# Two blocks of a triangular inversion in one product, X kept in PSUM

## The chip, the cores and the metric

One core of a Trainium2 chip. The metric is the device time of one execution in microseconds (us), as the median of several runs. TensorE works beside VectorE, ScalarE, GpSimd and the DMA queues; they are ordered by semaphores that the kernel sets by hand.

## The reference, cut to what matters

A two-layer encoder trunk over 512 positions of width 1024. A layer is a half-step SwiGLU, a mixer, and a second half-step SwiGLU. The mixer projects the normed input and runs eight DeltaNet heads of width 128 beside a convolution branch. Of a head this matters:

```
q, k, v = silu(conv4(h @ w_in))                      # taps over four positions
m   = (k*beta @ k.T) * decay_strict                  # strictly lower triangular, per chunk
u,w = solve_triangular(I + m, [v*beta, k*beta*exp(gc)])
v_new = u - w @ S ;  o = (q*exp(gc)) @ S + attn @ v_new ;  S = S*exp(g_last) + kd.T @ v_new
```

The kernel works in four chunks of 128 positions and inverts I + m once for each chunk.

## The kernel before, in words

Everything is float32. A dense product is three products of rounded parts (w_hi and w_lo with the high and the low part of the input), of 512 columns each. A dense unit is one block of 128 output columns: 8 k-tiles x 3 = 24 such matmuls. A head has six units (q, k, v, the output gate, and two for the convolution branch), cut into 72 halves, "H", of two matmuls each.

A round of the function head (one on each engine) does the dense work of the next head, rd, and the DeltaNet work of this head, rn. PE_ORDER (lines 87 to 92) is TensorE's order written out by hand: H and the names of DeltaNet steps. There are eight rounds with DeltaNet work a layer, 16 in all; in the last of a layer the dense units are gate columns (rd is None), and in the first of a layer the tail of a head before is missing (before=False).

The inversion: NT holds minus m, transposed, masked by the decay. XT starts as the identity with the 2x2 blocks filled in (x2T, line 1386); x2t transposes it, and X2 copies it to X in SBUF. Then six levels double the block size. A level forms y = NT x X for all four chunks (four 128x128 products into bank 1), ScalarE copies it out (Y), TensorE forms xy = XT x Y (bank 2), and VectorE copies under a mask those elements of bank 2 that belong to this level's new blocks into X (line 1347; into XT at the last level, whose product is taken the other way round). Four transposes xt give the next XT by way of ScalarE. After the last level vn0 uses XT, and the chain over the four chunks (p, vn, os) follows.

Each engine goes through its own list in order. These are the places that the steps below touch:

- VectorE, lines 1322 to 1325 and 1342 to 1348: behind the mask copy of level n it works off behind[n]. "c" is the convolution input, (0, j), (1, j), (2, j) are tap j of the short convolutions of q, k, v of the next head (conv_tap, line 1178), "t" is a tap of the 31-tap convolution, "oF", "ohi", "olo" are the tail of the head before. The first tap, j = 0, waits for ScalarE's q_tap, k_tap or v_tap (line 1182). Ahead of level 0 stand the v product (vT), two late taps, attnT and two more late taps.
- ScalarE, lines 899 to 979: its list has level(lv), dense_steps(t) (it takes unit t from PSUM; for q, k, v a raw copy and one scaled tap, lines 874 and 880), and hi(c) (w_hi of weight slot c, and with residue the negative of the raw weights into w_lo; GpSimd then has a DMA add the raw weights onto it, line 1570).
- GpSimd, lines 1619 to 1631: square_sum, rk (a power), mean_root (a power; waits for VectorE's vE), deci (the decay under a mask, 128x512), lo(c0 + 3), qd (128x512).
- TensorE's tail steps are so (column sums of attn) and fb (a spread).

Of the kernel before, what the change touches and what calls it, by code (L numbers as in the profile page):

```python
# [114 lines left out]
def trunk(nc, x, ffn1_norm, ffn1_w_gate, ffn1_w_up, ffn1_w_down, mix_norm, w_in, qkv_conv_w, a_log,  # L115
# [1581 lines left out]
```

## Time and profile before

| | us |
|---|---|
| runs | 2908.36, 2915.28, 2915.95; median 2915.28 |
| the profiled execution | 2912.12, span 2910.3 |
| busy in the span | PE 2835.3, VectorE 1661.6, ScalarE 1103.3, GpSimd 335.4 |

The page has matmul records whose durations overlap: the engine is pipelined, so the distance between two starts, not the duration, is what an instruction takes from it. An fp32 128x128 product leaves two records, a transpose and a dense matmul one. "[0.31 <-DVE XT L1386]" says that the engine sat idle 0.31 us ahead of the row, until VectorE's instruction of line 1386 was done. "x4" means four instructions merged into one row.

### The profile page before, as it was taken

The numbers are of one execution on the slowest core, as the hardware profiler recorded it, in microseconds if no ns is written. First come the engines' busy times: TensorE is split into PE (matmuls) and PEld (weight loads), VectorE is DVE, ScalarE is ACT, GpSimd is POOL, SyncE is SP. The second block draws the span as 40 slices with busy tenths as digits, with TensorE's granted clock in tenths as the row PEclk, the third lists the DMA queues.
The fourth block names the chain that finished last, engine by engine and source line by source line (L and its number), as shares of the span: only waits on it lengthen the run. The fifth ranks groups of instructions, "written<-read, shape, count | busy, mean of one in ns | idle before, by whom it ended". The sixth has DMA issues, their size and how long they took to land.

```text
span 2910.3 us, 37509 instructions
## 1 busy us (share of the span) xinstructions
PE 2835.3 (97%) x13920; PEld 2365.2 (81%) x13920; DVE 1661.6 (57%) x2465; ACT 1103.3 (38%) x1650; POOL 335.4 (12%) x292
## 2 busy tenths in 40 slices
PE   7999989999999999999999999899999999999999
PEld 6888867888887888888888888688888878888887
DVE  5554346888887345554345543578788853555432
ACT  3322245555554233332322223455465532333221
POOL 1000021211222010000000001211121310200001
PEclk8999999999999999999999999999999999999999
DMA  4333386786664533333333335768867554233332
GB/s 142 101 94 96 90 126 108 108 111 118 112 117 74 110 94 94 94 102 94 96 95 100 94 92 100 128 105 105 120 108 115 116 75 105 87 100 95 94 97 68
DMA packets 479201, 296.80 MB, mean 102 GB/s; under 512 B 12181, under 2 KB 462869, under 8 KB 479093
## 3 DMA queue, kind: packets, MB, share of 16 engines
q1 hardware_dynamic: 462964, 236.63, 38.3%
q0 software_dynamic: 16128, 58.73, 10.5%
q8 instruction: 68, 1.11, 0.2%
q14 instruction: 41, 0.33, 0.0%
HBM read 234.51 MB, written 2.10 MB: 81 GB/s over the span
## 4 chain that ended last, share of the span: by engine, by line
PE 84%; DVE 5%; ACT 5%; DMA 3%; issue 2%; POOL 1%; SPq 0%; POOLq 0%; DVEq 0%; ACTq 0%
PE bank L428 82%; PE bank L565 2%; DMA w_lo<-raw 1%; DMA raw<-in_w_in 1%; DVE cacc L1274 1%; ACT w_hi L781 1%; ACT w_lo L783 1%; ACT NT L926 1%; ACT kd L932 0%; DVE w_lo L1048 0%; DMA prow<-in_qkv_conv_w 0%; DVE XT L1386 0%; DVE mg_lo L1512 0%; ACT thv L922 0%; DVE g_lo L1064 0%
## 5 line engine op out<-in xcount | busy, mean ns | idle before, releaser
L781 ACT ACTIVATE w_hi<-raw 128x1024 fp32r<-128x1024 f32 x448 | 472.3, 1057 | 635.1 <-PE bank L428 614.7
L1048 DVE TENSOR_TENSOR w_lo<-raw,w_hi 128x1024 fp32r<-128x1024 f32 x336 | 412.9, 1229 | 507.6 <-ACT w_hi L781 507.6
L428 PE MATMUL bank<-h_hi,w_hi 128*128 128x512 f32 x1504 | 591.0, 393 | 13.2 <-DVE h_lo L1073 6.0
L428 PE MATMUL bank<-h_lo,w_hi 128*128 128x512 f32 x1504 | 588.5, 391 | 0.0
L428 PE MATMUL bank<-h_hi,w_lo 128*128 128x512 f32 x1504 | 588.4, 391 | 0.0
L1274 DVE SCALAR_TENSOR_TENSOR cacc<-c_raw,ncol,cacc 128x512 f32<-128x512 f32 x464 | 381.1, 821 | 7.8
L428 PE MATMUL bank<-g_lo,w_hi 128*128 128x512 f32 x928 | 380.9, 410 | 0.0
L428 PE MATMUL bank<-g_hi,w_lo 128*128 128x512 f32 x928 | 379.8, 409 | 0.0
L428 PE MATMUL bank<-g_hi,w_hi 128*128 128x512 f32 x928 | 376.5, 406 | 0.0
L428 PEld LDWEIGHTS bank<-h_hi,w_hi 128*128 128x128 f32 x1504 | 284.3, 189 | 74.7 <-issue 10.8
L428 PEld LDWEIGHTS bank<-h_hi,w_lo 128*128 128x128 f32 x1504 | 284.2, 189 | 59.8
L428 PEld LDWEIGHTS bank<-h_lo,w_hi 128*128 128x128 f32 x1504 | 284.5, 189 | 58.8
L428 PE MATMUL bank<-act_hi,w_hi 128*128 128x512 f32 x704 | 274.0, 389 | 0.0
L428 PE MATMUL bank<-act_hi,w_lo 128*128 128x512 f32 x704 | 273.9, 389 | 0.0
L428 PE MATMUL bank<-act_lo,w_hi 128*128 128x512 f32 x704 | 273.9, 389 | 0.0
L809 ACT ACTIVATE hf<-hf 128x512 f32<-128x512 f32 x88 | 55.6, 632 | 450.2 <-DVE hf L1101 450.2
L1578 POOL TENSOR_TENSOR ssq<-ssq,sqb 128x512 f32<-128x512 f32 x42 | 54.2, 1290 | 1418.5 <-ACT sqb L791 1418.5
L428 PEld LDWEIGHTS bank<-g_lo,w_hi 128*128 128x128 f32 x928 | 176.9, 191 | 27.5
L428 PEld LDWEIGHTS bank<-g_hi,w_hi 128*128 128x128 f32 x928 | 176.3, 190 | 27.3
L428 PEld LDWEIGHTS bank<-g_hi,w_lo 128*128 128x128 f32 x928 | 176.6, 190 | 25.8
L1570 POOL DMA_DIRECT2D w_lo<-raw x112 | 97.5, 871 | 598.6 <-ACT w_lo L783 593.6
L428 PEld LDWEIGHTS bank<-act_lo,w_hi 128*128 128x128 f32 x704 | 132.1, 188 | 27.5
(245 smaller groups left out, 3713.2 us busy)
## 6 DMA issues: line engine op xcount, KB each, us to landing
raw<-in_w_in SPq DMA_DIRECT2D x128, 512.0 KB, 8.7
w_lo<-raw POOLq DMA_DIRECT2D x112, 512.0 KB, 7.0
raw<-in_ffn_w_gate SPq DMA_DIRECT2D x88, 512.0 KB, 3.8
raw<-in_ffn_w_up SPq DMA_DIRECT2D x88, 512.0 KB, 3.8
raw<-in_ffn_w_down SPq DMA_DIRECT2D x64, 512.0 KB, 3.9
raw<-in_ffn_w_down SPq DMA_DIRECT2D x32, 384.0 KB, 3.4
raw<-in_w_a_out SPq DMA_DIRECT2D x16, 512.0 KB, 5.1
raw<-in_w_b_out SPq DMA_DIRECT2D x16, 512.0 KB, 4.1
```

Source lines behind the costliest of these rows:

```text
L428: return nc.tensor.matmul(o, a, b, start=start, stop=stop, **kw)
L565: m = nc.tensor.transpose(o[:, c * P:c * P + P], a[:, c * P:c * P + P], ident)
L781: nc.scalar.activation(w_hi[c % SLOTS][:, :], raw[c % SLOTS][:, :], ACT.Copy).then_inc(hi_done, 1)
L783: nc.scalar.activation(w_lo[c % SLOTS][:, :], raw[c % SLOTS][:, :], ACT.Copy, scale=-1.0).then_inc(neg_done, 1)
L809: nc.scalar.activation(sg_f[c // 2][:, :], sg_f[c // 2][:, :], ACT.Silu).then_inc(silu_done, 1)
L926: a = nc.scalar.activation(NT[:, c * P:c * P + P], bank[1][:, c * P:c * P + P], ACT.Square, accum_out=ksum[:, c:c + 1])
L1048: tt(w_lo[c % SLOTS][:, :], raw[c % SLOTS][:, :], w_hi[c % SLOTS][:, :].bitcast(F32), ALU.subtract).then_inc(lo_v, 1)
L1274: stt(out=dst, in0=src, scalar=ncol[:, j:j + 1], in1=cacc[:, :], op0=ALU.mult, op1=ALU.add).then_inc(taps, 1)
L1570: pool.dma_start(out=w_lo[c % SLOTS][:, :].bitcast(F32), in_=raw[c % SLOTS][:, :], accum_op=ALU.add).then_inc(lo_g[c % SLOTS], 16)
L1578: tt(ssq[:, :], ssq[:, :], sqb[m % 2][:, :], ALU.add).then_inc(sums, 1)
```

## The change

- Only the odd columns of NT (the odd one of each pair of blocks) and the odd and even halves of X are used. GpSimd packs the odd column blocks of NT for each level into 256 columns of a free tile (n0 to n5 in Y, dec and thv). ScalarE packs X from PSUM into two halves of 256 columns: odd (XO) and even (XE).
- A level is now two transposes of XO (xt, into bank 2), two products y of packed NT with XE (two chunks share one 128x128 product, into bank 1), a ScalarE copy XT of 256 columns, a VectorE product of y with a mask of block pairs into YD (yd), and two products xy that are added to the even blocks of X where it stands, in bank 0 of PSUM.
- After level 5 ScalarE copies X out whole (XF), four transposes xtf follow, and ScalarE copies those (XTF); vn0 waits for that.
- TensorE's order: levels 1 to 4 have six H each in place of seven, the others stand around xtf and vn0. VectorE's first mask product stands where its first mask copy stood; two taps are put behind level 5.
- ScalarE's order: dense_steps(0), (1), (2) stand behind halves(1), (3), (5), and halves(n) waits for xy of level n - 1. vs and the negatives move as well. A round without DeltaNet work has a function of its own, first_head, with the old order.
- GpSimd's order: deci waits for so and stands ahead of mean_root, n0 and n1 behind it, n2 to n5 behind qd and vT.

```diff
 LEVELS = 6
-I_LASTT = I_LV + LEVELS
-N_CONST = I_LASTT + 1
+N_CONST = I_LV + LEVELS
...
 s = 2 << lv
-mats.append(((r // s) % 2 == 1) & (c // s == r // s - 1))
-    mats.append(mats[-1].T)
+mats.append(r // s == c // s)
     return np.ascontiguousarray(np.stack(mats, 1).astype(np.float32))
...
-PE_ORDER = "H H gr H H kt kk H kq H so H H x2t vt H H y0 fb H H xy0".split()
+PE_ORDER = "H H gr H H kt kk H kq H so H H x2t vt H H xt0 y0 fb H H xy0".split()
 for _l in range(1, LEVELS):
-    PE_ORDER += f"H H H H xt{_l - 1} y{_l} H H H xy{_l}".split()
-PE_ORDER += "H H vn0 H H os0".split()
+    PE_ORDER += ("H H H " if _l < LEVELS - 1 else "H H H H ").split() + f"xt{_l} y{_l} H H H xy{_l}".split()
+PE_ORDER += "H H H xtf H H H vn0 H H os0".split()
 for _c in range(1, NC):
     PE_ORDER += f"H H p{_c} H H vn{_c} H H H os{_c}".split()
...
 DVE_STEPS = ["hs", "kT", "dmin", "qT", "skE", "rden", "bnk2", "neg", "NT", "x2T", "vT", "attnT"]
-DVE_STEPS += [f"x{_l}" for _l in range(LEVELS)]
+DVE_STEPS += [f"yd{_l}" for _l in range(LEVELS)]
 DVE_STEPS += ["vn0", "s0"]
 for _c in range(1, NC):
-ACT_STEPS = ["thk", "thq", "XTI", "thv", "ksq", "decT", "eg", "kd", "sgc", "X2", "Y0", "vs"]
-for _l in range(1, LEVELS):
-    ACT_STEPS += [f"XT{_l - 1}", f"Y{_l}"]
-ACT_STEPS += ["qsq"]
-POOL_STEPS = ["rk", "deci", "qd"]
+ACT_STEPS = ["thk", "thq", "XTI", "thv", "ksq", "decT", "eg", "kd", "sgc"]
+for _l in range(LEVELS):
+    ACT_STEPS += [f"XO{_l}", f"XE{_l}", f"XT{_l}"]
+ACT_STEPS += ["vs", "XF", "XTF", "qsq"]
+POOL_STEPS = ["rk", "deci", "n0", "n1", "qd"] + [f"n{_l}" for _l in range(2, LEVELS)]
 ACT_DENSE = ["q_raw", "q_tap", "k_raw", "k_tap", "v_raw", "v_tap", "g_th", "val", "gt_th"]
 DVE_DENSE = ["dcol", "q1", "q2", "q3", "k1", "k2", "k3", "v1", "v2", "v3"]
...
 hb = [*hf, *sqb]
+YD = sb("YD", [2 * P])
 arena = place[0]
...
+def alternate(t, lv, odd):
+    return t[:, :].rearrange("p (b t s) -> p b t s", t=2, s=2 << lv)[:, :, odd, :]
+def packed(t, at, lv):
+    return t[:, at * 2 * P:at * 2 * P + 2 * P].rearrange("p (b s) -> p b s", s=2 << lv)
+NO = [(t, i) for t in (Y, dec, thv) for i in range(2)]
 def whole(col):
...
                 ac("eg")
-                turn(bank[0], XT, name)
+                for c in range(NC):
+                    t = slice(c * P, c * P + P)
+                    m = mm(bank[0][:, t], XT[:, t], ident, start=(c == 0), stop=(c == NC - 1), is_transpose=True)
+                m.then_inc(*pe_dn.step(name))
             elif name[0] == "y":
                 lv = int(name[1:])
-                ac("X2")
-                ac("kd")
-                if lv:
-                    ve(f"x{lv - 1}")
-                each(bank[1], NT, X, name)
+                ac(f"XE{lv}")
+                pe.wait_ge(po_dn.sem, po_dn.after(rn, f"n{lv}"))
+                t, at = NO[lv]
+                for q in range(2):
+                    m = mm(bank[1][:, q * P:q * P + P], t[:, (at * 2 + q) * P:(at * 2 + q + 1) * P], X[:, (2 + q) * P:(3 + q) * P])
+                m.then_inc(*pe_dn.step(name))
             elif name[:2] == "xy":
                 pass
+            elif name == "xtf":
+                ve("attnT")
+                ac("XF")
+                turn(bank[3], X, name)
             elif name[:2] == "xt":
-                ve("attnT")
-                ve(f"x{name[2:]}")
-                turn(bank[3], X, name)
+                ac(f"XO{name[2:]}")
+                for q in range(2):
+                    m = nc.tensor.transpose(bank[2][:, q * P:q * P + P], X[:, q * P:q * P + P], ident)
+                m.then_inc(*pe_dn.step(name))
             elif name[:2] == "vn":
                 c = int(name[2:])
                 else:
-                    ve(f"x{LEVELS - 1}")
+                    ac("XTF")
                 mm(bank[1][:, 0:P], XT[:, c * P:c * P + P], (R[:, :] if c else vs[:, 0:P])).then_inc(*pe_dn.step(name))
             elif name[:2] == "os":
...
         def xy(lv, rn):
-            pe.wait_ge(ac_dn.sem, ac_dn.after(rn, f"Y{lv}"))
-            if lv < LEVELS - 1:
-                each(bank[2], XT, Y, f"xy{lv}")
-            else:
-                each(bank[2], Y, XT, f"xy{lv}")
+            pe.wait_ge(ac_dn.sem, ac_dn.after(rn, f"XT{lv}"))
+            pe.wait_ge(ve_dn.sem, ve_dn.after(rn, f"yd{lv}"))
+            even = alternate(bank[0], lv, 0)
+            nb = P // (2 << lv)
+            for q in range(2):
+                m = mm(even[:, q * nb:q * nb + nb, :], XT[:, q * P:q * P + P], YD[:, q * P:q * P + P].rearrange("p (b s) -> p b s", s=2 << lv),
+                       start=False, stop=True, skip_group_check=True)
+            m.then_inc(*pe_dn.step(f"xy{lv}"))
         def run_stage(name, rn):
...
         if residue:
-            nc.scalar.activation(w_lo[c % SLOTS][:, :], raw[c % SLOTS][:, :], ACT.Copy, scale=-1.0).then_inc(neg_done, 1)
+            negative(c)
+    def negative(c):
+        nc.scalar.activation(w_lo[c % SLOTS][:, :], raw[c % SLOTS][:, :], ACT.Copy, scale=-1.0).then_inc(neg_done, 1)
     def square_x(rn, m, upd):
...
+        def silu_halves(rd):
+            act.wait_ge(pe_dn.sem, pe_dn.after(rd - 1, "xtf"))
+            act.wait_ge(ve_ds.sem, ve_ds.after(rd, "k3"))
+            nc.scalar.activation(Y[:, :], ka[:, :], ACT.Tanh).then_inc(*ac_dn.step("thk"))
+            nc.scalar.activation(X[:, :], qa[:, :], ACT.Tanh).then_inc(*ac_dn.step("thq"))
         def head(dense, rn):
...
-            def level(lv):
-                if lv:
-                    pe_(f"xt{lv - 1}")
-                    nc.scalar.activation(XT[:, :], bank[3][:, :], ACT.Copy).then_inc(*ac_dn.step(f"XT{lv - 1}"))
-                pe_(f"y{lv}")
-                nc.scalar.activation(Y[:, :], bank[1][:, :], ACT.Copy).then_inc(*ac_dn.step(f"Y{lv}"))
...
+            def halves(lv):
+                pe_(f"xy{lv - 1}" if lv else "x2t")
+                nc.scalar.activation(packed(X, 0, lv), alternate(bank[0], lv, 1), ACT.Copy).then_inc(*ac_dn.step(f"XO{lv}"))
+                nc.scalar.activation(packed(X, 1, lv), alternate(bank[0], lv, 0), ACT.Copy).then_inc(*ac_dn.step(f"XE{lv}"))
+            def turned(lv):
+                pe_(f"xt{lv}")
+                nc.scalar.activation(XT[:, 0:2 * P], bank[2][:, 0:2 * P], ACT.Copy).then_inc(*ac_dn.step(f"XT{lv}"))
+            def squares(*ms):
+                if gates:
+                    for m in ms:
+                        c_square(m)
...
+            halves(0)
+            turned(0)
+            halves(1)
             dense_steps(0, *dense)
...
+            turned(1)
+            hi(Rd, c0 + 4)
+            halves(2)
+            turned(2)
+            negative(c0 + 4)
+            halves(3)
+            squares(0, 1)
+            dense_steps(1, *dense)
+            turned(3)
+            hi(Rd, c0 + 5)
+            halves(4)
+            turned(4)
+            negative(c0 + 5)
+            halves(5)
+            squares(2, 3)
+            dense_steps(2, *dense)
+            turned(5)
+            hi(Rd, c0 + 6)
+            act.wait_ge(po_dn.sem, po_dn.after(rn, "rk"))
+            pe_("vt")
...
+            pe_(f"xy{LEVELS - 1}")
+            nc.scalar.activation(X[:, :], bank[0][:, :], ACT.Copy).then_inc(*ac_dn.step("XF"))
+            pe_("xtf")
+            nc.scalar.activation(XT[:, :], bank[3][:, :], ACT.Copy).then_inc(*ac_dn.step("XTF"))
+            negative(c0 + 6)
+            squares(4, 5)
+            dense_steps(3, *dense)
+            hi(Rd, c0 + 7, residue=True)
+            squares(6)
+            dense_steps(4, *dense)
+            hi(Rd, c0 + 8, residue=not gates)
+            nc.scalar.activation(NT[:, :], qT[:, :], ACT.Square, scale=float(np.sqrt(P * EPS))).then_inc(*ac_dn.step("qsq"))
+            squares(KT - 1)
             if not gates:
...
+                silu_halves(rd)
             dense_steps(5, *dense)
...
+            pe_("os3")
+            nc.scalar.activation(attn[:, :], bank[4][:, :], ACT.Square, scale=float(np.sqrt(1.0 / P))).then_inc(*ac_tl.step("osq"))
             hi(Rd, c0 + 9, residue=not gates)
...
                       ("t", (1, 0), "t", (1, 1), "t", (1, 2)), ("t", "t", "t", "t", "t", "t"),
-                      ((2, 0), "t", (2, 1), "t", (2, 2), "t"), ()]
+                      ((2, 0), "t", (2, 1), "t", (2, 2), "t"), ("t", "t")]
             def put(items):
...
                 if dn:
-                    pe_(f"xy{lv}")
-                    t, at = (X, I_LV + lv) if lv < LEVELS - 1 else (XT, I_LASTT)
-                    dve.sem_inc(xy_seen, 1)
-                    nc.vector.copy_predicated(chunked(t), where(at), chunked(bank[2])).then_inc(*ve_dn.step(f"x{lv}"))
+                    pe_(f"y{lv}")
+                    tt(YD[:, :].rearrange("p (q c) -> p q c", q=2), bank[1][:, 0:2 * P].rearrange("p (q c) -> p q c", q=2),
+                       cst[:, I_LV + lv:I_LV + lv + 1, :].broadcast_to([P, 2, P]), ALU.mult).then_inc(*ve_dn.step(f"yd{lv}"))
                 put(behind[lv])
...
             if rn is not None:
+                def odd_columns(lv):
+                    nc.gpsimd.tensor_copy(packed(*NO[lv], lv), alternate(NT, lv, 1)).then_inc(*po_dn.step(f"n{lv}"))
                 if before:
                     square_sum(rn - 1)
                 tt(sm[:, 3, :], sm[:, 0, :], pw[:, 1, :], ALU.pow).then_inc(*po_dn.step("rk"))
+                ac("decT")
+                if before:
+                    pool.wait_ge(pe_tl.sem, pe_tl.after(rn - 1, "so"))
+                tt(chunked(attn), chunked(dec), each_chunk(I_INCL), ALU.mult).then_inc(*po_dn.step("deci"))
+                ve("NT")
+                odd_columns(0)
+                odd_columns(1)
                 if before:
                     mean_root(rn - 1)
-                ac("decT")
-                tt(chunked(attn), chunked(dec), each_chunk(I_INCL), ALU.mult).then_inc(*po_dn.step("deci"))
                 lo(Rd, G, c0 + 3)
                 ac("eg")
                 tt(qd[:, :], qd[:, :], qT[:, :], ALU.mult).then_inc(*po_dn.step("qd"))
+                ve("vT")
+                pool.wait_ge(po_dn.sem, po_dn.after(rn, "deci"))
+                for lv in range(2, LEVELS):
+                    odd_columns(lv)
             for t in range(4):
                 if rn is None and t < 2:
```

## Rows read from the trace of the kernel before

**Rows 1.** The page, part 1: busy us, share of the span, instructions.

```profile
PE 2835.3 (97%) x13920; PEld 2365.2 (81%) x13920; DVE 1661.6 (57%) x2465; ACT 1103.3 (38%) x1650; POOL 335.4 (12%) x292
```

**Rows 2.** Order of time, TensorE, one level: start us, duration, engine, line, operation, operands.

```profile
801.89 0.61 PE L565 MATMUL bank<-cst,X 128*128 128x128 f32 x4
...
803.15 0.48 PE L428 MATMUL bank<-g_hi,w_lo 128*128 128x512 f32 x1
...
804.63 1.05 PE L428 MATMUL bank<-Y,XT 128*128 128x128 f32 x8
805.43 0.48 PE L428 MATMUL bank<-g_hi,w_lo 128*128 128x512 f32 x1
...
807.37 0.60 PE L565 MATMUL bank<-cst,X 128*128 128x128 f32 x4
```

**Rows 3.** The same view, TensorE: landmarks of the same head.

```profile
792.54 0.95 PE L428 MATMUL bank<-ones,attn 128*128 128x1 f32 x8
...
794.84 0.66 PE L565 MATMUL bank<-cst,XT 128*128 128x128 f32 x4 [0.31 <-DVE XT L1386]
...
799.15 1.05 PE L428 MATMUL bank<-Y,XT 128*128 128x128 f32 x8
...
826.46 1.05 PE L428 MATMUL bank<-XT,Y 128*128 128x128 f32 x8
...
828.54 0.46 PE L428 MATMUL bank<-vs,XT 128*128 128x128 f32 x2
```

**Rows 4.** The same view, VectorE: the mask copies behind xy0 to xy4.

```profile
800.99 0.73 DVE L1347 COPY_PREDICATED X<-cst,bank 128x512 f32<-128x512 int32 x1
...
805.83 0.74 DVE L1347 COPY_PREDICATED X<-cst,bank 128x512 f32<-128x512 int32 x1 [0.52 <-PE bank L428]
...
811.29 0.74 DVE L1347 COPY_PREDICATED X<-cst,bank 128x512 f32<-128x512 int32 x1 [1.34 <-PE bank L428]
...
816.75 0.74 DVE L1347 COPY_PREDICATED X<-cst,bank 128x512 f32<-128x512 int32 x1 [0.78 <-PE bank L428]
...
822.21 0.76 DVE L1347 COPY_PREDICATED X<-cst,bank 128x512 f32<-128x512 int32 x1
```

**Rows 5.** The same view, VectorE, ahead of level 0.

```profile
794.05 0.73 DVE L1386 COPY_PREDICATED XT<-cst,NT 128x512 f32<-128x512 int32 x1 [0.17 <-ACT kd L932]
...
795.56 2.54 DVE L1274 SCALAR_TENSOR_TENSOR cacc<-c_raw,ncol,cacc 128x512 f32<-128x512 f32 x2
798.02 0.68 DVE L1397 TENSOR_TENSOR attn<-attn,bank 128x512 f32<-128x512 f32 x1
798.62 1.66 DVE L1274 SCALAR_TENSOR_TENSOR cacc<-c_raw,ncol,cacc 128x512 f32<-128x512 f32 x1
```

**Rows 6.** The same view, ScalarE: q_raw and q_tap.

```profile
799.35 0.60 ACT L874 ACTIVATE q_raw<-bank 128x512 f32<-128x512 f32 x1 [0.77 <-PE bank L428]
799.85 0.68 ACT L880 ACTIVATE qa<-bank,dcol 128x512 f32<-128x512 f32 x1
```

**Rows 7.** The same view, GpSimd, same stretch: mean_root, deci, qd.

```profile
794.91 1.38 POOL L1650 TENSOR_TENSOR sm<-sm,pw 128x4 f32<-128x4 f32 x1 [1.69 <-DVE sm L1431]
796.27 1.28 POOL L1627 TENSOR_TENSOR attn<-dec,cst 128x512 f32<-128x512 f32 x1
...
798.16 1.57 POOL L1631 TENSOR_TENSOR qd<-qd,qT 128x512 f32<-128x512 f32 x1
```

**Rows 8.** Order of time, all engines, first head of the first layer.

```profile
452.85 1.27 POOL L1627 TENSOR_TENSOR attn<-dec,cst 128x512 f32<-128x512 f32 x1
...
453.69 1.02 DVE L1386 COPY_PREDICATED XT<-cst,NT 128x512 f32<-128x512 int32 x1 [0.17 <-ACT kd L932]
```

**Rows 9.** TensorE's longest wait after the heads, then stretches: PE, PEld, DVE, ACT, POOL, PEclk, DMA.

```profile
913.49 0.50 PE L428 MATMUL bank<-o_hi,w_hi 128*128 128x512 f32 x1 [2.04 <-DVE o_lo L1440]
...
912.00:916.00 4.00, 2.51 (x8) 2.04 (x9) 3.93 (x8) 1.26 (x2) 0.00 (x0) 0.81 0.62 123
916.00:920.00 4.00, 4.00 (x15) 3.15 (x14) 2.81 (x6) 2.45 (x5) 1.67 (x1) 0.76 0.13 28
```

More of the change, by code:

```diff
@@ L897, in c_square, with first_head @@
                     nc.scalar.activation(dst[:, :], c_all[:, m, :], ACT.Square).then_inc(cf_done, 1)
+                def first_head(dense):
+                    Rd, c0, rd = dense
+                    dense_steps(0, *dense)
+                    norm_hi(l, range(4))
+                    hi(Rd, c0 + 4, residue=True)
+                    for t in range(1, 5):
+                        if t == 3:
+                            ab_first()
+                        dense_steps(t, *dense)
+                        if t == 1:
+                            norm_hi(l, range(4, KT))
+                        hi(Rd, c0 + t + 4, residue=True)
+                    silu_halves(rd)
+                    dense_steps(5, *dense)
+                    hi(Rd, c0 + 9, residue=True)
+                def silu_halves(rd):
[3 more added lines that the diff above has]
+                    nc.scalar.activation(X[:, :], qa[:, :], ACT.Tanh).then_inc(*ac_dn.step("thq"))
                 def head(dense, rn):
@@ L940, in head @@
-                    dense_steps(0, *dense)
-                    if rn is not None:
-                        act.wait_ge(po_dn.sem, po_dn.after(rn, "rk"))
-                        pe_("vt")
-                        for c in range(NC):
-                            a = nc.scalar.activation(vs[:, c * P:c * P + P], bank[4][:, c * P:c * P + P], ACT.Copy, scale=sm[:, 3, c:c + 1])
-                        a.then_inc(*ac_dn.step("vs"))
-                    if rn is None:
-                        norm_hi(l, range(4))
@@ L949, in head @@
-                    hi(Rd, c0 + 4, residue=True)
-                    for t in range(1, 5):
-                        if rn is None and t == 3:
-                            ab_first()
-                        if rn is not None:
-                            for lv in ((1, 2), (3, 4), (5,), ())[t - 1]:
-                                level(lv)
-                        if gates:
-                            c_square(2 * t - 2)
-                            if t < 4:
-                                c_square(2 * t - 1)
-                        dense_steps(t, *dense)
-                        if rn is None and t == 1:
-                            norm_hi(l, range(4, KT))
-                        hi(Rd, c0 + t + 4, residue=not gates or t < 4)
@@ new lines, in head @@
+                    act.wait_ge(ve_ds.sem, ve_ds.after(rn, "v3"))
+                    nc.scalar.activation(thv[:, :], va[:, :], ACT.Tanh).then_inc(*ac_dn.step("thv"))
+                    act.wait_ge(po_tl.sem, po_tl.after(rn - 1, "sum"))
+                    pe_("kt")
+                    for c in range(NC):
+                        a = nc.scalar.activation(NT[:, c * P:c * P + P], bank[1][:, c * P:c * P + P], ACT.Square, accum_out=ksum[:, c:c + 1])
+                    a.then_inc(*ac_dn.step("ksq"))
@@ new lines, in head @@
+                    ve("dmin")
+                    nc.scalar.activation(dec[:, :], dec[:, :], ACT.Exp).then_inc(*ac_dn.step("decT"))
+                    nc.scalar.activation(qd[:, :], bank[0][:, :], ACT.Exp).then_inc(*ac_dn.step("eg"))
+                    for c in range(NC):
+                        a = nc.scalar.activation(kd[:, c * P:c * P + P], bank[1][:, c * P:c * P + P], ACT.Copy, scale=hs[:, HS_KD, c:c + 1])
+                    a.then_inc(*ac_dn.step("kd"))
+                    act.wait_ge(ve_tl.sem, ve_tl.after(rn - 1, "og"))
@@ new lines, in head @@
+                    act.wait_ge(ve_sg.sem, ve_sg.after(rn, "sg"))
+                    nc.scalar.activation(sgc[:, :], sgn[:, :], ACT.Copy).then_inc(*ac_dn.step("sgc"))
+                    halves(0)
+                    turned(0)
+                    halves(1)
+                    dense_steps(0, *dense)
+                    turned(1)
[4 more added lines that the diff above has]
+                    halves(3)
@@ new lines, in head @@
+                    for c in range(NC):
+                        a = nc.scalar.activation(vs[:, c * P:c * P + P], bank[4][:, c * P:c * P + P], ACT.Copy, scale=sm[:, 3, c:c + 1])
+                    a.then_inc(*ac_dn.step("vs"))
+                    pe_(f"xy{LEVELS - 1}")
+                    nc.scalar.activation(X[:, :], bank[0][:, :], ACT.Copy).then_inc(*ac_dn.step("XF"))
+                    pe_("xtf")
+                    nc.scalar.activation(XT[:, :], bank[3][:, :], ACT.Copy).then_inc(*ac_dn.step("XTF"))
@@ L970, in head @@
+                    negative(c0 + 6)
[7 more added lines that the diff above has]
+                    squares(KT - 1)
                     if not gates:
-                        pe_(f"xy{LEVELS - 1}", rd - 1)
@@ L972, in head @@
[L972 to L974 removed]
+                        silu_halves(rd)
                     dense_steps(5, *dense)
[L976 to L978 removed]
+                    pe_("os3")
```

37 lines of the change are left out of this document (3 added, 34 removed).

## The prediction

> **What bounds the kernel now.** Four views, in this order. The page's first part: TensorE is busy 97% of the span, VectorE 57%, ScalarE 38%, so what TensorE is given to do, and where it is made to wait, is the time [rows 1]. The change lies in the inversion levels of the 16 DeltaNet heads, so next the order of time on TensorE over one level of one head. Each level issues xt and y, six dense matmuls, xy, eight dense matmuls, and nothing waits in between: 5.48 us from one xt to the next [rows 2]. From these starts: eight dense matmuls take 1.94 us and six 1.48 us, so one is 0.23 us and the first after an fp32 product costs 0.10 us more; xy (four fp32 products) takes 0.80 us, 0.20 each; xt and y together 1.26 us, so a transpose is 0.11 us. Third, the same head's landmarks: so is issued at 792.54, x2t at 794.84, xy0 at 799.15, xy5 at 826.46, vn0 at 828.54 [rows 3]. Fourth, VectorE beside it: between two of its mask copies it is idle only 0.52, 1.34, 0.78 and 0.00 us [rows 4]. So in the levels TensorE sets the pace, but VectorE has under one microsecond a level to spare, and that is what matters here.
>
> **What the change takes off TensorE.** Per head y and xy go from 48 fp32 products to 24: 24 x 0.20 = 4.8 us. Transposes go from 20 (xt0 to xt4) to 12 + 4 (xt0 to xt5, xtf): 4 x 0.11 = 0.44 us. One more edge costs 0.10. If TensorE alone counted, a head would lose 5.1 us and 16 heads 82 us. A level would be 12 x 0.23 + 0.22 + 0.40 + 0.40 + 0.20 = 3.98 us, with only 6 + 6 dense matmuls to cover what the other engines do; the last one, with 14, is 4.45. (x2t is still four instructions; as fp32 products they would be 4 x 0.09 = 0.4 us dearer. I take nothing, since the transpose flag stays.)
>
> **What it puts on the others.** VectorE: the mask copy of 512 columns steps in 0.62 us; the masked product of 256 is bounded by nothing and by the 0.68 us of a 512-wide one with a PSUM operand [rows 5]; I take 0.41 long and 0.33 as a step, half of the data part. ScalarE: XO and XE read 256 PSUM columns each in place of one 512-wide read of 0.60 (q_raw is such a one, [rows 6]); a step lies between 0.25 (half) and 0.50 (nothing saved, or the stride costs); I take 0.33. GpSimd: six copies of 256 elements. Nothing like them is in the trace; 1.28 us for 512 elements with two inputs is the nearest row [rows 7] and the upper end, nothing the lower; half the elements and fewer inputs, I take 0.45. The final X and X-transpose copies, and the DMA issues (lo(c0+3) under 1 us later, lo(c0+6) about 6 us later), have free time: a unit is 24 dense matmuls, 5.6 us at the least, and a slot returns after four units.
>
> **The step that decides: the convolution taps.** VectorE works in order. Behind the level 0 mask it has q's taps (second item), behind level 2 k's (second item), behind level 4 v's (first item), and each waits for ScalarE's q_tap, k_tap, v_tap. Today q_raw and q_tap run before xy0's copy and end 1.4 us after xy0 starts [rows 3, 6], so the taps find them ready. In the change dense_steps(0), (1) and (2) stand behind halves(1), (3) and (5), that is behind xy0, xy2 and xy4, and these wait for VectorE's own masks yd0, yd2, yd4. Count from the start T of such an xy: ScalarE sees it at T + 0.65 (a group of four matmul records, 0.60 long, as xt in rows 2); XO and XE take 2 x 0.33; raw 0.50; tap 0.68 long: ready at T + 2.5. VectorE was done with the mask at T - 0.14. It has 0.7 us of other work before q's and k's first tap and none before v's. So it idles 2.0, 2.0 and 2.6 us a head, in an engine that had under a microsecond a level to spare.
>
> Levels, T to T. VectorE's work behind each mask copy follows from rows 4 (distance, less idle, less 0.62): 3.7, 3.5, 4.06 and 4.84 us for levels 0 to 3; level 4 has the six items of level 2's kind, 4.06.
> - 0 to 1: q tap at 2.53, then five more items (3.0), mask 0.41, 0.14 to reach TensorE: 6.1 us. TensorE is ready at 3.98.
> - 1 to 2: VectorE -0.22 + 3.5 + 0.55 = 3.85; TensorE 3.98 decides.
> - 2 to 3: 2.53 + 3.4 + 0.55 = 6.5.
> - 3 to 4: -0.22 + 4.84 + 0.55 = 5.1.
> - 4 to 5: 2.53 + 4.06 + 0.55 = 7.1.
> Together 28.8 us against 27.31 now [rows 3]: +1.5.
>
> **Ahead of level 0.** Now xy0 needs only Y0; in the change it needs yd0, which VectorE reaches only after its early taps, where today's mask copy started at 801.0 [rows 4], 1.85 us after xy0. On top come GpSimd's operations. The rows show that a VectorE operation with two SBUF operands stands still beside a large GpSimd one: beside deci (796.27 to 797.55) two taps took 2.54 us instead of 1.5, beside qd one took 1.66 instead of 0.75, while attnT with its PSUM operand kept its 0.68 [rows 5, 7]; and in the first head, where deci runs early, the x2T copy took 1.02 instead of 0.73 [rows 8]. The change moves deci ahead of vE: it starts when so is done, near 793.5 [rows 3], and ends near 794.75; x2T, which starts at 794.05 today [rows 5], then ends about 0.6 later, and x2t with it. n0 then delays the v product by 0.45, n1 a tap by 0.25, qd a tap as today, n2 the last tap by 0.45. Added up: x2T ends at 795.35, v at 796.4, two taps, attnT, two taps with qd between and n2: 801.65, mask and way to TensorE: xy0 at 802.2 instead of 799.15, +3.0 us. With no delay by GpSimd at all the same walk gives +1.6; with every copy at 1.3 us and ahead of the taps, +5. n3 to n5 fall into the wait for q_tap.
>
> A rule weighed: the Trainium skill, "SBUF — State Buffer", section "Who interferes with whom", says that a VectorE instruction with two SBUF inputs and a GpSimd one that reads SBUF block each other for the whole instruction. For deci and qd the trace agrees; for the pow of mean_root (128x4, 1.38 us) it does not: the tap that starts at 795.56 inside it is not late [rows 5, 7]. By the rule the moved mean_root would hold a tap for up to 1.4 us more a head, some 20 us in all; I follow the row. For the copies the Trainium skill, "GPSIMD Engine Reference", section "Engine selection", has one-input operations run roughly at line rate, by which one would be an estimated 0.2 us; no row here shows one, and the sum doesn't use it.
>
> **After level 5.** Today vn0 follows xy5 by 2.08 us. In the change it follows two copies: xy5 0.40 + edge and six dense 1.48 + xtf 0.44 + 1.48 = 3.8 us. XF and XTF (each ready about 0.6 us ahead of need) hide under the dense matmuls. +1.7. Before xtf and vn0 together as many dense matmuls are issued as today, and from vn0 to the next x2t nothing on the path changes: ScalarE's run into the key squares sets x2T, and the two taps taken from there were not on it.
>
> **Clock.** TensorE would now wait 2 to 2.7 us before xy3 and xy5. Today, after a wait of 2.04 us at 911.5, the granted clock was 0.81 and 0.76 in the next two 4 us stretches [rows 9]: (0.19 + 0.24) x 4 / 0.5 = 3.4 us at 1.2 GHz instead of 2.4, from about 1 us behind the wait, 1.7 us of work lost. After xy3 level 4 would be 5.7 instead of 5.1 (+0.6); after xy5 the 3.8 us to vn0 lose all 1.7. After x2t and xy0 VectorE is later still and hides it. +2.3.
>
> **Sum.** A head whose dense work is the next head's: 3.0 + 1.5 + 1.7 + 2.3 = +8.5 us; there are 7 a layer, 14. The last head of a layer has the gate columns beside it and no taps to wait for; its levels give 4.05 + 3.98 + 3 x 5.1 = 23.3, so 3.0 - 4.0 + 1.7 = +0.7, twice. 14 x 8.5 + 1.4 = 120 us on the profiled execution's 2912.1 (span 2910.3): 3032; the median of the three runs is 2915.3, 3 above it, and scatter is 8. I say 3030.
>
> **Rivals.**
> - The waits bind but GpSimd does not block and the clock holds: 14 x (1.6 + 1.5 + 1.7) = 67 less 2 x 0.7: about 2978. For it: the waits of rows 9 lie outside the heads, and mine are worked out, not seen. Against it: that one of 2.04 us was enough there. Chance 0.25.
> - Everything worse: copies near 1.3 us, XO and XE at 0.5 a step (0.34 more in each of three chains), clock also lost after x2t and xy0: 11 to 12 us a head, about 3075. For it: a stride of two elements at level 0. Chance 0.13.
> - The other sign: VectorE keeps up and TensorE's work decides. It must have q_tap by 0.55 us after xy0 rather than 2.5, which only holds if ScalarE could take q ahead of the halves; its order is fixed, so I see it only if levels were far slower on VectorE today than on paper. If the waits cost nothing and only level 3's 5.1 us of taps binds, a head gains 5.1 - 1.1 - 1.6 = 2.4 us: about 2875; at the limit 2830. It decides from a combined wait under 5 us a head. Chance 0.07.
> - They cancel (gain on TensorE equals the waits), or the masked form issues what it did before: 2915. Chance 0.05.
> The forecast itself has 0.50. Its own range is 3000 to 3060; with the rivals until 2 in 10 is left out, 2965 to 3070. Measurement tells a change from none beyond about 0.3%, 9 us: slower 0.88, same 0.05, faster 0.07.
>
> **What would show it.** Right: the first q, k and v taps each stand behind ScalarE's tap with 2 to 2.6 us of idle VectorE; TensorE's xy1, xy3 and xy5 wait for the mask product by about 2 us; fp32 products from 48 to 24 a head and about 77 us less TensorE work; x2T longer than 0.73; granted clock under 1 in the heads; xy5 to vn0 of 3.8 us or more. Wrong: vn0 less than today's 33.7 us after x2t; VectorE's taps without idle time ahead of them; GpSimd's copies over 1 us.

## The result and the profile after

The changed kernel takes 3021.49 us (median of 4 runs, 3017.46 to 3023.61), the kernel before on the same chip 2915.61 (2908.36 to 2919.0): ratio 1.0375, 95% interval 1.0359 to 1.0391, 3.7% slower. The forecast was 3030. The profiled execution's span grew from 2910.3 to 3019.7.

The page after, part 1, as [rows 1]. TensorE has 832 records fewer, 52 in each of 16 heads, and is busy for 93% of the span, not 97%.

```profile
PE 2806.0 (93%) x13088; PEld 2305.5 (76%) x13088; DVE 1650.5 (55%) x2465; ACT 1104.4 (37%) x1778; POOL 382.1 (13%) x388
```

The waits (waiting line, releaser, total us, times, longest). The taps' three rows make 98.5 us over 14 heads, 7.0 a head.

```profile
PE bank L437 <- DVE YD L1405: 136.0, 71, 3.1
...
DVE va L1246 <- ACT va L905: 39.3, 14, 3.2
...
DVE ka L1246 <- ACT ka L905: 31.7, 14, 2.6
...
DVE qa L1246 <- ACT qa L905: 27.5, 14, 2.4
```

Order of time, TensorE, one middle head: x2t, xy0 to xy5, xtf, vn0, where [rows 2, 3] had no wait but x2t's.

```profile
837.20 0.94 PE L437 MATMUL bank<-cst,XT 128*128 128x128 f32 x4 [1.05 <-DVE XT L1445]
...
844.26 0.68 PE L437 MATMUL bank<-YD,XT 128*128 128x128 f32 x4 [1.34 <-DVE YD L1405]
...
850.23 0.68 PE L437 MATMUL bank<-YD,XT 128*128 128x128 f32 x4 [1.83 <-DVE YD L1405]
...
855.78 0.61 PE L437 MATMUL bank<-YD,XT 128*128 128x128 f32 x4
...
862.06 0.68 PE L437 MATMUL bank<-YD,XT 128*128 128x128 f32 x4 [2.23 <-DVE YD L1405]
...
866.99 0.68 PE L437 MATMUL bank<-YD,XT 128*128 128x128 f32 x4 [0.80 <-DVE YD L1405]
...
874.02 0.68 PE L437 MATMUL bank<-YD,XT 128*128 128x128 f32 x4 [2.44 <-DVE YD L1405]
...
876.71 1.05 PE L574 MATMUL bank<-cst,X 128*128 128x128 f32 x4
```

VectorE beside it, as [rows 4, 5]: x2T, the v product, late taps (first a pair, then one alone), the first masked product, and q's, k's and v's first tap, each behind its wait.

```profile
835.71 1.44 DVE L1445 COPY_PREDICATED XT<-cst,NT 128x512 f32<-128x512 int32 x1 [0.18 <-ACT kd L989]
...
837.11 0.82 DVE L1416 SCALAR_TENSOR_TENSOR va<-thv,va 128x512 f32<-128x512 f32 x1
...
838.27 1.54 DVE L1334 SCALAR_TENSOR_TENSOR cacc<-c_raw,ncol,cacc 128x512 f32<-128x512 f32 x2
...
840.32 2.67 DVE L1334 SCALAR_TENSOR_TENSOR cacc<-c_raw,ncol,cacc 128x512 f32<-128x512 f32 x1
...
843.70 0.41 DVE L1405 TENSOR_TENSOR YD<-bank,cst 128x256 f32<-128x256 f32 x1
...
846.74 0.75 DVE L1246 SCALAR_TENSOR_TENSOR qa<-q_raw,dcol,qa 128x512 f32<-128x512 f32 x1 [1.93 <-ACT qa L905]
...
858.18 0.75 DVE L1246 SCALAR_TENSOR_TENSOR ka<-k_raw,dcol,ka 128x512 f32<-128x512 f32 x1 [2.57 <-ACT ka L905]
...
869.47 0.75 DVE L1246 SCALAR_TENSOR_TENSOR va<-v_raw,dcol,va 128x512 f32<-128x512 f32 x1 [2.63 <-ACT va L905]
```

ScalarE behind xy0 (844.26), as [rows 6]: XO, XE, and only then q_raw and the tap.

```profile
844.98 0.39 ACT L962 ACTIVATE X<-bank 128x256 f32<-128x256 f32 x1 [3.45 <-PE bank L437]
845.26 0.38 ACT L963 ACTIVATE X<-bank 128x256 f32<-128x256 f32 x1
845.53 0.60 ACT L899 ACTIVATE q_raw<-bank 128x512 f32<-128x512 f32 x1
846.00 0.70 ACT L905 ACTIVATE qa<-bank,dcol 128x512 f32<-128x512 f32 x1
```

GpSimd, as [rows 7]: deci first, then the copies n0 and n1 (two to a row), a DMA issue, qd, and the copies n2 and n3. The single late tap at 840.32 runs beside qd and these last two.

```profile
835.28 1.28 POOL L1689 TENSOR_TENSOR attn<-dec,cst 128x512 f32<-128x512 f32 x1 [0.41 <-PE bank L437]
836.50 1.69 POOL L1680 COPY Y<-NT 128x256 f32<-128x256 f32 x2
...
839.12 0.91 POOL L1629 DMA_DIRECT2D w_lo<-raw  x1
839.79 1.56 POOL L1698 TENSOR_TENSOR qd<-qd,qT 128x512 f32<-128x512 f32 x1
841.02 1.00 POOL L1680 COPY dec<-NT 128x256 f32<-128x256 f32 x2
```

Stretches of the same head, columns as in [rows 9]: the granted clock is full in the stretch that holds xy3 (862.06) and in one between xy4 and xy5, and at half for part of the time after xy1 (850.23) and xy5 (874.02).

```profile
852.00:856.00 4.00, 4.00 (x17) 3.35 (x17) 2.55 (x4) 1.34 (x2) 0.41 (x1) 0.69 0.00 0
860.00:864.00 4.00, 1.94 (x11) 1.66 (x12) 3.93 (x7) 0.66 (x2) 0.00 (x0) 1.00 0.34 68
868.00:872.00 4.00, 3.58 (x19) 2.65 (x17) 2.53 (x4) 3.67 (x10) 0.00 (x0) 1.00 0.61 116
872.00:876.00 4.00, 1.98 (x9) 1.73 (x10) 3.28 (x6) 0.74 (x2) 0.00 (x0) 0.87 0.60 129
876.00:880.00 4.00, 4.00 (x17) 3.28 (x16) 0.24 (x1) 2.20 (x4) 0.07 (x1) 0.70 0.00 0
```

In the table a row is one head in the middle of a layer, read from TensorE's starts in the order of time; "next" is vn0 to the next x2t. Heads of one kernel differ in single cells, mostly by whether a half clock fell there; where that matters the text says so.

| us | x2t to xy0 | xy0-1 | 1-2 | 2-3 | 3-4 | 4-5 | xy5 to vn0 | next |
|---|---|---|---|---|---|---|---|---|
| before | 4.31 | 5.48 | 5.46 | 5.46 | 5.45 | 5.46 | 2.08 | 22.37 |
| after | 7.06 | 5.97 | 5.55 | 6.28 | 4.93 | 7.03 | 5.31 | 22.99 |
| unit first | 7.05 | 5.56 | 3.87 | 5.29 | 4.93 | 4.99 | 3.74 | 22.99 |
| taps later | 7.06 | 3.96 | 3.88 | 3.89 | 4.30 | 4.42 | 3.64 | 22.98 |
| copies on ScalarE | 6.73 | 5.97 | 5.56 | 6.28 | 4.93 | 7.02 | 5.31 | 22.99 |
| copies on ScalarE, deci back | 6.70 | 5.97 | 3.96 | 6.28 | 4.93 | 7.02 | 5.32 | 22.30 |
| mask early | 4.24 | 6.55 | 3.95 | 6.28 | 4.94 | 7.02 | 5.33 | 22.99 |
| old kernel, units late | 4.31 | 5.59 | 6.03 | 5.59 | 6.42 | 5.59 | 4.34 | 23.85 |
| first combination | 6.23 | 3.96 | 3.88 | 3.88 | 3.88 | 4.33 | 3.64 | 23.9 |
| last combination | 4.33 | 4.25 | 3.96 | 3.88 | 3.88 | 4.33 | 3.64 | 22.29 |

### The profile page after: what moved, and what is told of

It is laid out like the page before. It is cut to its first block, busy times and chain, and to the rows that moved or that the text cites. A ratio compares the mean times of both kernels' runs of the same rounds, so it can differ in the third digit from the quotient of the medians.

```text
span 3019.7 us, 36035 instructions
## 1 busy us (share of the span) xinstructions
PE 2806.0 (93%) x13088; PEld 2305.5 (76%) x13088; DVE 1650.5 (55%) x2465; ACT 1104.4 (37%) x1778; POOL 382.1 (13%) x388
## 4 chain that ended last, share of the span: by engine, by line
PE 73%; DVE 15%; ACT 6%; issue 3%; DMA 1%; POOL 0%; SPq 0%; ACTq 0%; POOLq 0%; DVEq 0%
PE bank L437 72%; DVE cacc L1334 6%; DVE ka L1246 1%; DVE qa L1246 1%; DVE va L1246 1%; DMA w_lo<-raw 1%; DVE YD L1405 1%; ACT w_hi L802 1%; ACT w_lo L808 1%; ACT NT L983 1%; PE bank L574 1%; ACT X L963 1%; ACT kd L989 0%; DVE w_lo L1108 0%; DVE va L1416 0%
## 5 line engine op out<-in xcount | busy, mean ns | idle before, releaser
L437 PE MATMUL bank<-g_hi,w_hi 128*128 128x512 f32 x928 | 400.2, 431 | 1.1 <-DMA w_lo<-raw 1.1
L437 PE MATMUL bank<-g_hi,w_lo 128*128 128x512 f32 x928 | 393.2, 424 | 0.0
L437 PE MATMUL bank<-g_lo,w_hi 128*128 128x512 f32 x928 | 390.2, 420 | 0.0
L437 PEld LDWEIGHTS bank<-g_hi,w_lo 128*128 128x128 f32 x928 | 184.9, 199 | 31.7
L437 PEld LDWEIGHTS bank<-g_lo,w_hi 128*128 128x128 f32 x928 | 186.2, 201 | 29.0
L437 PEld LDWEIGHTS bank<-g_hi,w_hi 128*128 128x128 f32 x928 | 185.7, 200 | 27.2 <-DMA w_lo<-raw 1.3
L437 PE MATMUL bank<-YD,XT 128*128 128x128 f32 x384 | 69.7, 308 | 136.1 <-DVE YD L1405 136.0
```

The costliest lines, as they stand in the source:

```text
L437: return nc.tensor.matmul(o, a, b, start=start, stop=stop, **kw)
```

## The experiments

Times are medians; ratios are to the kernel before, on the same chip.

**e1_unit_first.** Are the taps' waits the place of ScalarE's units in its order?

```diff
-halves(1); dense_steps(0, *dense)     # and so for 3 / 1 and 5 / 2
+dense_steps(0, *dense); halves(1)
```

> The changed kernel with ScalarE taking q, k and v (raw copy and tap) out of PSUM ahead of halves(1), (3) and (5) instead of behind them. Theory (VectorE's taps wait for ScalarE's taps, which wait for xy): the taps are ready 1.4 us after the start of xy0, xy2, xy4 instead of 2.5, so the idle time of VectorE ahead of them falls from 1.9, 2.6 and 2.6 to about 0.9, 1.5 and 1.5 us, the levels 0 to 1, 2 to 3 and 4 to 5 get about 1.1 us shorter each, a head 3.2 us, with some of the lost clock back up to 5 us: 2950 to 2976 us. Rival (GpSimd's copies and its hold on VectorE are the cause): no level behind level 0 changes, 3010 to 3025 us.

2930.38 us, ratio 1.0057 (1.0041 to 1.0074): 91 us back, and 20 below the range expected. q's wait is all but gone (0.8 us in all), and:

```profile
DVE ka L1246 <- ACT ka L905: 18.3, 14, 1.5
...
DVE va L1246 <- ACT va L905: 8.2, 14, 0.6
```

So the waits come from ScalarE's order. With them the half clock after xy5 went too (5.31 to 3.74), and level 1 to 2 fell from 5.55 to 3.87. A half clock is left behind xy0: in this head the granted clock was 0.50 in a 2 us stretch from 1 us behind xy0, and level 0 to 1 took 5.56, where it took 3.97 in heads with the full clock.

**e2_taps_later.** The same waits, kept in ScalarE's order but covered: VectorE takes q's, k's and v's taps one level later.

```diff
-behind = [("c", (0, 0), "oF", (0, 1), "ohi", (0, 2)), ("olo", "t", "t", "t", "t"), ...
+behind = [("c", "oF", "t", "ohi", "t"), ("olo", (0, 0), "t", (0, 1), "t", (0, 2)), ("t",) * 5,
+          ("t", (1, 0), ...), ("t",) * 4, ("t", (2, 0), "t", (2, 1), "t", (2, 2))]
```

> The changed kernel with VectorE's list alone changed: q's taps stand behind the mask product of level 1, k's behind level 3, v's behind level 5, and long taps in their place. ScalarE's order stays. Theory (waits for the taps): no wait is left, the levels take 4.0, 4.3, 4.2, 4.4 and 4.5 us instead of 5.97, about 4.75, 6.28, about 5.2 and 7.0, so 8 us less; the wait before xy5 goes and with it the half clock behind it, xy5 to vn0 falls from 5.3 to about 3.8: 9.5 us a head, 2890 to 2905 us. Rival (GpSimd): above 3000 us. Rival (xy5 to vn0 is long for the two copies, not for the clock): the levels shorten, but 5.3 us stay, about 2915 us.

2887.35, ratio 0.9915 (0.9899 to 0.9932), 3 us below the range. The taps' waits are gone from the list, and both rivals fail: the time is far from 3000, and xy5 to vn0 is 3.64. The order of a list in VectorE's program is the difference between 3.7% slower and 0.9% faster. In five of the twelve middle heads level 0 to 1 still took 5.28 to 5.56; in one of these, looked at in 2 us stretches, the granted clock was 0.50 behind xy0.

**e3_copies_on_scalar.** What GpSimd's copies cost the path: ScalarE makes n0 to n5.

```diff
-nc.gpsimd.tensor_copy(packed(*NO[lv], lv), alternate(NT, lv, 1))
+nc.scalar.activation(packed(*NO[lv], lv), alternate(NT, lv, 1), ACT.Copy)
```

> The changed kernel with the six copies n0 to n5 made by ScalarE instead of GpSimd (n0 and n1 ahead of halves(0), n2 to n5 behind turned(0)); GpSimd keeps deci ahead of mean_root. Theory: only the part ahead of level 0 shrinks, where a late tap of 2.7 us falls to about 1.7; x2t to xy0 from 7.06 to about 5.5 us, the levels stay as they are: 16 x 1.6 = 26 us, 2990 to 3000 us. Rival (GpSimd is the whole cause): 2920 us or less.

3020.19, ratio 1.0359 (1.0332 to 1.0386): no change, a miss. x2t to xy0 fell by 0.33 us only. VectorE's first two late taps, then GpSimd's DMA issue and qd, in the order of time (x2t at 772.26):

```profile
772.98 3.48 DVE L1346 SCALAR_TENSOR_TENSOR cacc<-c_raw,ncol,cacc 128x512 f32<-128x512 f32 x2
```

```profile
773.67 0.91 POOL L1641 DMA_DIRECT2D w_lo<-raw  x1
774.33 1.57 POOL L1704 TENSOR_TENSOR qd<-qd,qT 128x512 f32<-128x512 f32 x1
```

Two taps that take 1.5 us undisturbed, and took 1.54 in the changed kernel, took 3.48. Without n0 and n1 ahead of it, qd starts 2.07 us behind x2t in place of 2.59 and meets this pair; the single tap that it held before (2.67) now takes 0.74. The hold has moved from one tap to another and is about as long. It is put down to qd and not to the DMA issue: in the kernel before more than fifty taps ran beside nothing but such an issue, and each took 0.74 to 0.76.

**e4_deci_back.** e3 with mean_root ahead of deci again, as in the kernel before.

```diff
-ac("decT"); pool.wait_ge(so); deci; mean_root(rn - 1)
+mean_root(rn - 1); ac("decT"); deci
```

> e3_copies_on_scalar with GpSimd's old order: mean_root ahead of deci. Theory (deci holds VectorE's two-operand instructions): the x2T copy falls from 1.43 to 0.73 us and vn0 to x2t from 23.0 to about 22.35 us; deci then holds a late tap instead and attnT waits for it, so x2t to xy0 grows from 6.73 to about 7.4: the whole stays within 10 us of e3, 3010 to 3030 us. Rival (the copy is long for another reason): it stays at 1.4 us.

2997.42, ratio 1.0295 (1.0275 to 1.0315), 23 us under e3 and 13 under the range. The x2T copy:

```profile
764.98 0.74 DVE L1457 COPY_PREDICATED XT<-cst,NT 128x512 f32<-128x512 int32 x1 [0.18 <-ACT kd L991]
```

It is 0.74 for 1.44, and next fell from 22.99 to 22.30: the moved deci costs 0.69 us a head by its place. That makes 11 of the 23. Most of the rest is in level 1 to 2, 3.96 in every middle head, with no half clock behind xy1.

**e5_mask_early.** The first masked product ahead of the two late taps.

```diff
-first = ("l", "l")
-behind = [("c",
+first = ()
+behind = [("l", "l", "c",
```

> The changed kernel with the two taps that stand ahead of the first mask product put behind it. Theory: x2t to xy0 falls from 7.06 to about 5.6 us, but VectorE does the same two taps before the wait for q_tap or behind it, so xy0 to xy1 grows from 5.97 to about 7.4: no change, 3010 to 3030 us. Rival (a stall ahead of xy0 counts in full): 16 x 1.5 less, about 2997 us.

2981.51, ratio 1.0244 (1.0205 to 1.0282): 40 us won where I expected none, more than the rival's gain too. x2t to xy0 is 4.24, as before the change (5.50 in three of the twelve middle heads); xy0 to xy1 is only 0.6 longer, and xy1 to xy2 is 3.95 without a half clock. VectorE:

```profile
761.11 0.42 DVE L1405 TENSOR_TENSOR YD<-bank,cst 128x256 f32<-128x256 f32 x1
761.44 2.33 DVE L1334 SCALAR_TENSOR_TENSOR cacc<-c_raw,ncol,cacc 128x512 f32<-128x512 f32 x1
...
765.29 0.75 DVE L1246 SCALAR_TENSOR_TENSOR qa<-q_raw,dcol,qa 128x512 f32<-128x512 f32 x1
```

The two taps now run where VectorE had waited for q_tap (no wait stands ahead of 765.29). The k and v waits are unchanged (31.0 and 37.6 us).

**b1_units_late_in_before.** The suspected cause put alone into the kernel before: q, k, v taken behind the XT copy of levels 1, 3, 5.

```diff
 nc.scalar.activation(XT[:, :], bank[3][:, :], ACT.Copy)
+if lv in (1, 3, 5):
+    dense_steps(lv // 2, *dense)
```

> The kernel before, untouched in TensorE's, VectorE's and GpSimd's lists; ScalarE alone takes q, k and v behind the XT copy of levels 1, 3 and 5 instead of ahead of it. Theory: this alone makes the taps wait 1.8, 2.4 and 3.1 us, of which the slack of a level takes up to a microsecond each: about 4 us a head in 14 heads, 55 us: 2950 to 2990 us. Rival (the taps' wait only hurts together with the shorter levels): within 10 us of 2913.

2979.68, ratio 1.0233 (1.021 to 1.0257), within the range. The old algorithm loses 67 us by that order alone. x2t to vn0 is 4.2 us longer in a middle head, with 2.25 us of wait ahead of vn0. In ten of the twelve middle heads vn0 to the next x2t took 23.8 to 24.3 us in place of 22.36; in the head of the table the granted clock was 0.50 in a 2 us stretch behind vn0. The same three waits are there:

```profile
DVE va L1190 <- ACT va L880: 38.5, 14, 2.8
...
DVE ka L1190 <- ACT ka L880: 35.0, 14, 2.5
...
DVE qa L1190 <- ACT qa L880: 27.1, 14, 2.5
```

**v1_best, v2_balanced, v3_balanced_deci_back.** The edits put together: copies on ScalarE, first = (), taps one level later; then one more tap behind levels 4 and 5 each; then mean_root ahead of deci too.

```diff
+behind = [("l", "l", "c", "oF", "ohi"), ((0, 0), "olo", (0, 1), "t", (0, 2)), ("t",) * 4,
+          ((1, 0), ...), ("t",) * 4, ((2, 0), "t", (2, 1), "t", (2, 2), "t")]    # v1
+                  ("t",) * 5, ((2, 0), ..., "t", "t")]                           # v2, v3
```

> A version that should beat both: copies n0 to n5 on ScalarE, the first mask product ahead of the two late taps, q's, k's and v's taps behind levels 1, 3 and 5, and at most five items a level. Theory: every level is bound by TensorE (4 x 3.98 + 4.45 = 20.4 us), x2t to xy0 about 5.6, xy5 to vn0 3.8, the rest of the head 23.0 as in the changed kernel: 52.8 us against 56.1 before, 16 x 3.3 = 52 us, 2860 to 2870 us. Rival (VectorE's sum of work is the bound wherever it stands): about 2900 us. No gain over the kernel before would say that the 5 us of TensorE work a head are not on the path at all.

> v1_best with one tap more behind level 4 and one more behind level 5. In v1_best four taps were left for the end of the chunk chain, where they made gr wait for hs 1.9 us and vn0 to x2t was 23.9 to 25.5 us instead of 23.0; the levels had 0.4 to 0.9 us of idle VectorE. Theory: vn0 to x2t back to 23.0, the levels unchanged: 14 x 1.0 to 1.5 us less, 2835 to 2845 us. Rival: levels 4 to 5 or xy5 to vn0 grow by the same, 2857 us.

> v2_balanced with GpSimd's old order, mean_root ahead of deci, as in e4. Theory: the x2T copy is no longer held by deci, vn0 to x2t falls from 23.0 to 22.3 us as in e4, and x2t to xy0 (5.3 us) stays within 0.5 us: 16 x 0.7 = 11 us less, 2830 to 2842 us. Rival: deci then holds taps in front of an early mask product, x2t to xy0 grows by 0.7 us or more, no gain: 2848 us.

2857.24, ratio 0.9819 (0.9798 to 0.984), 3 us below its range; 2848.51, 0.9787 (0.9768 to 0.9806), less gain than expected; 2834.66, 0.9731 (0.9717 to 0.9745), within its range. In v1 four taps left over at the end of the head made TensorE wait:

```profile
655.63 0.65 PE L590 MATMUL bank<-cst,hs 128*128 128x128 f32 x4 [1.86 <-DVE hs L1424]
```

The last one is 2.7% faster than the kernel before, and no xy of its middle head waits:

```profile
764.49 0.68 PE L439 MATMUL bank<-YD,XT 128*128 128x128 f32 x4
...
768.73 0.68 PE L439 MATMUL bank<-YD,XT 128*128 128x128 f32 x4
...
772.70 0.61 PE L439 MATMUL bank<-YD,XT 128*128 128x128 f32 x4
```

The shorter heads meet a new limit. In the third head of the second layer vn0 to the next x2t took 33.93 us in place of 22.29: TensorE waited 3.73 us for a DMA onto w_lo, and 6.56 us ahead of x2t, where ScalarE had waited 6.13 us for the weights (raw). Between 1986 and 1990 us the DMA engines were busy 99%.

```profile
1986.19 0.80 PE L439 MATMUL bank<-g_hi,w_hi 128*128 128x512 f32 x1 [3.73 <-DMA w_lo<-raw]
...
2009.07 1.11 PE L439 MATMUL bank<-cst,XT 128*128 128x128 f32 x4 [6.56 <-DVE XT L1457]
```

In this place the kernel before took 25.57 us, the changed kernel 23.14, e2 31.30 and the first combination 31.03. So the last combination loses about 12 us to waits that begin with weight transfers.

**l0_before_light, l1_after_light, l3_v3_light.** Is it VectorE's amount of work or its waits? Three kernels with light taps: taps 1 to 29 of the long convolution leave out 384 of the 512 columns, so they don't compute the convolution branch.

```diff
-stt(out=dst, in0=src, ..., in1=cacc[:, :])
+stt(out=cacc[:, 0:P], in0=src[:, 0:P], ..., in1=cacc[:, 0:P])   # j < TAPS - 1
```

> The kernel before with taps 1 to 29 of the 31-tap convolution done on 128 of 512 columns; the convolution branch is wrong for it. It takes some 13 us of work a head off VectorE and nothing off TensorE. Theory (TensorE sets the pace in the kernel before): only the small waits ahead of x2t and vn0 go, 2895 to 2913 us. Rival (VectorE sets it): below 2880 us.

> The changed kernel with the same convolution cut. Theory (what costs is that q's, k's and v's taps start late, not how much VectorE has to do): the waits for the taps stay 1.9 to 2.6 us; xy0 to xy1 stays near 6 us, xy2 to xy3 and xy4 to xy5 fall only to about 5.6, xy3 to xy4 to 3.9; x2t to xy0 to about 5.6: some 5 us a head less than the changed kernel, 2930 to 2950 us, still above l0_before_light. Rival (VectorE's load is the cause): below l0_before_light, 2830 us or less.

> v3_balanced_deci_back with the same convolution cut: no VectorE wait is left in the heads. Theory (step 1 of the sum: 24 fp32 products and 4 transposes less a head, 5.1 us of TensorE, plus small waits of the kernel before that go): x2t to xy0 3.8, levels 19.9, xy5 to vn0 3.6, vn0 to x2t 22.3 us, 49.6 a head: 16 x 5.1 to 6.4 us below l0_before_light, 82 to 102 us: about 2810 to 2825 us.

2898.94 (ratio 0.9953, 0.9936 to 0.997), 2914.21 (1.0008, 0.9998 to 1.0018) and 2817.12 (0.9672, 0.9656 to 0.9689). l0 and l3 are within their ranges; l1 is 16 us below its own. VectorE relieved takes 107 us off the change and 15 off the kernel before, so its amount of work counts as well as the waits: without that work the change costs nothing against the full kernel before. The tap waits stay, 44.2, 40.6 and 26.0 us, and with them the change is 15 us slower than l0. The edits of the last combination are worth 187 us with the full taps (3021.49 to 2834.66) and 97 with the light ones (2914.21 to 2817.12). The slowdown needs both: taps that start late, and a VectorE with too little room to make up for it.

From x2t to vn0 a middle head takes 33.66 us in l0 and 27.88 in l3, 5.8 less.

## Why the prediction was right, point by point

**TensorE's saving**: 5.1 us a head and 82 in all by the sum; l0 less l3 is 81.8, but that the two agree so well is luck. The heads give 5.8 each from x2t to vn0, 94 in all. l3 then loses 7 more than l0 between vn0 and the next x2t, by one stretch of 34.56 us in the place of the last combination's weight waits, and the rest of the difference lies elsewhere. Levels without waits are 3.88 to 3.96 (3.98 in the sum), the last 4.33 (4.45).

**TensorE's busy time.** A sign named was 77 us less; the page shows 29.3 less (2835.3 to 2806.0). e2, with the same TensorE instructions, is busy for 2756.1 us, 79 less. Its mean granted clock is 0.984 against 0.970, so the 50 us between them are mostly work at half clock; some of them are hidden behind waits.

**Durations.** The masked product is 0.417 us in the mean (0.41), XO and XE step in 0.28 (0.33, a little too dear). A GpSimd copy takes 0.67, 0.86 and 1.01 us in the means of the three tiles (0.45): one and a half times to over twice the term, inside its bounds, and with the last just over the 1 us that was named as a sign of being wrong. On ScalarE the same copy takes 0.41 to 0.49.

**The taps' waits**: 7.0 us a head for 6.6. b1 and e1 show the cause from both sides, by adding it to the old kernel and by taking it from the new.

**Levels.** By the sum 28.8, with 0.6 of clock 29.4; in the table 29.76 and, in the heads where level 1 to 2 is 3.96, 28.2 to 29.2. The clock term had the right size and the wrong place: it fell sometimes behind xy1 (5.55 for 3.96) and sometimes behind xy3 (5.54 for 4.93), and after xy5 always. That the half clock costs 1.6 behind xy5 is shown by 5.31 against 3.74 in e1.

**Ahead of level 0**: +2.75 and +0.62 of x2T, 3.4 for 3.0. The total was near and its parts were not: the copies had 1.15 us of it in the sum, and taking them off GpSimd gave back 0.33 (e3), since qd then holds other taps. e5 shows what I had not seen: in most heads the whole 2.8 us hang on two taps that could stand elsewhere. The part of deci (0.6) is 0.69 by e4.

**After level 5**: 5.31 for 3.8 + 1.7.

**The count.** A middle head costs 8.1 within x2t to vn0 and 0.64 in next: 8.7 for 8.5. But there are 12 of these, not 14. The first head of a layer, which had 6.96 from x2t to xy0 before and has 3.80 after, costs only 1.3 + 0.64. There the kernel before had qd beside the v product, which took 2.22 us and made TensorE wait 1.46; in the change n0 and n1 push qd behind it, and it takes 0.89. The last head costs 2.0, not 0.7. So 12 x 8.7 + 2 x 1.9 + 2 x 2.0 = 112, against 109.4 in the span; the kernel before has some 7 us of single longer stretches between its heads, the changed one under 2, and 3.5 of the difference lie outside the heads. The two first heads made the 120 too large by 13; the last ones and the middle ones gave 5 back. So it is partly luck that 3030 lies as near to 3021 as it does; the mechanism, waits of 7.0 us a head and a middle head of 8.7, is not.

**The rivals.** That GpSimd doesn't block and the clock holds (2978) falls by the x2T copy of 1.44 us and the clock rows. That VectorE keeps up falls by its waits; e2 and the last combination show what it would have been worth. That everything is worse (3075) falls by the steps of XO and XE, 0.28 and not 0.5; that gain and waits cancel (2915) falls by the time.

## What to carry to other kernels

Read an engine that is busy for half of the span by its order, not its share: an instruction that waits in it holds everything behind. When a rewrite adds a hand-over to an in-order engine inside a chain, move what that engine has to wait for elsewhere by as much, and keep small unblocked items ahead of it; here this turned 3.7% slower into 2.7% faster with the same arithmetic. Price a hold by what is left beside it: taking one GpSimd instruction away can put the next into its place. And after a gain look at the heads one by one: here one of sixteen met waits on weight transfers that the slower kernel hardly had.

## What the runs showed of the hardware beyond that

- A 512-wide tap beside qd (1.56 us) and the two copies into dec took 2.67 us, and 3.04 in another head, for 0.75 undisturbed and 1.66 beside qd alone [rows 5]. GpSimd's DMA issue alone held no tap (0.74 to 0.76). In e3 the second tap of the pair began about 0.6 us before qd's row and was held all the same; why stays open.
- The x2T copy (two SBUF operands, predicated) took 1.44 beside deci and 0.73 without.
- One-input VectorE work is held as well: dcol, 0.17 to 0.18 us alone (the last combination), took 0.38 beside the copies.
- mean_root's power (1.00 us, at 838.16) again held nothing: the pair of taps beside it took 1.54.
- The half clock came behind xy1 after a wait of 1.83 us, and behind xy5 after 2.44, but in this head not behind xy3 after 2.23. What decides that stays open.
